# Three GLA state products in one run: the middle one moves to a PSUM bank of its own

### Which function is being tuned?

```python
kv = jnp.einsum('bhncd,bhncv->bhndv', kc * jnp.exp(total - cum), vc)
decay = jnp.exp(total[:, :, :, 0, :])

def step(s, inp):
    dec, kv_n = inp
    return dec[..., None] * s + kv_n, s

s0 = jnp.zeros((bsz, GLA_HEADS, GLA_DK, GLA_DV), f32)
_, s_prev = lax.scan(step, s0, (jnp.moveaxis(decay, 2, 0), jnp.moveaxis(kv, 2, 0)))
o = o + jnp.einsum('bhncd,bhndv->bhncv', q_dec, jnp.moveaxis(s_prev, 0, 2))
```

### Which lines change?

The product on rows 64 to 127 is issued between the other two and without a wait, and it writes `B_Y` instead of the middle of `B_B`. The semaphore `kvs_ready` is raised once in a pass instead of twice, after the last of the three. In a layer's last pass TensorE first waits until VectorE has made its sixth `y_mul`. VectorE reads the second sum from `B_Y`.

```diff
                         pe.wait_ge(vs_ready, it + 1)
+                        if last:
+                            pe.wait_ge(hf_ready, l * 32 + (16 + 5 + 1))
                         mm(ps[:, B_B, 0:P], probt[0:64, 0, :], vs[0:64, 0, :], start=True, stop=True)
+                        mm(ps[:, B_Y, 0:P], probt[64:128, 0, :], vs[64:128, 0, :], start=True, stop=True)
                         mm(ps[:, B_B, 2 * P:3 * P], probt[0:64, 1, :], vs[0:64, 1, :], start=True,
-                           stop=True).then_inc(kvs_ready, 1)
-
-                    def gla_states2():
-                        pe.wait_ge(kvs_ready, it * 2 + 1)
-                        mm(ps[:, B_B, P:2 * P], probt[64:128, 0, :], vs[64:128, 0, :], start=True,
                            stop=True).then_inc(kvs_ready, 1)
...
-                             17: [mla_turn], 20: [mla_out], 22: [gla_scores], 25: [gla_states, gla_states2],
+                             17: [mla_turn], 20: [mla_out], 22: [gla_scores], 25: [gla_states],
...
                     def gla_state():
-                        dve.wait_ge(kvs_ready, it * 2 + 2)
+                        dve.wait_ge(kvs_ready, it + 1)
                         own.do(V.tensor_copy(st[:, 0, :], ps[:, B_B, 0:P]))
...
-                                                          in1=ps[:, B_B, P * c:P * c + P], op0=ALU.mult, op1=ALU.add)
+                                                          in1=ps[:, B_Y, 0:P] if c == 1 else ps[:, B_B, 2 * P:3 * P],
+                                                          op0=ALU.mult, op1=ALU.add)
```

### What did one profiled run look like?

How to read it: one execution, slowest core, us unless ns; L and a number is a source line. 1 busy time by engine, 2 the same in 40 slices (tenths; PEclk the granted TensorE clock), 3 DMA queues, 4 the chain that set the end, 5 groups by cost and what they waited for, 6 DMA issues and landing times. The chain is left out here.

```text
span 2861.7 us, 55833 instructions
## 1 busy us (share of the span) xinstructions
PE 2796.1 (98%) x16152; PEld 2408.0 (84%) x16152; DVE 1993.0 (70%) x3284; ACT 1571.7 (55%) x2812; POOL 746.3 (26%) x813
## 2 busy tenths in 40 slices
PE   6999999999999999999989999999999999999997
PEld 4888888888888888888878888888888888888886
DVE  8899999755565567555588999986565555855555
ACT  5555555655565565444455555555565555644443
POOL 3255554300001023111134555551011000311111
PEclk9999999999999999999999999999999999999998
DMA  6765656655555546766646565655555555566675
GB/s 224 253 184 174 183 175 183 179 159 163 165 160 168 162 148 205 217 208 210 207 142 209 176 182 176 185 171 178 165 160 167 162 158 156 169 210 216 210 210 174
DMA packets 276412, 522.65 MB, mean 183 GB/s; under 512 B 30912, under 2 KB 33872, under 8 KB 275280
## 3 DMA queue, kind: packets, MB, share of 16 engines
q1 hardware_dynamic: 257360, 477.13, 55.4%
q10 hardware_dynamic: 18944, 44.18, 4.8%
HBM read 508.60 MB, written 16.78 MB: 184 GB/s over the span
## 5 line engine op out<-in xcount | busy, mean ns | idle before, releaser
L294 PE MATMUL ps<-hb,w 128*128 128x512 f32 x5824 | 2047.7, 395 | 7.3 <-POOL hb L1542 6.1
L973 DVE TENSOR_TENSOR w<-raw,w 128x512 fp32r<-128x512 f32 x1760 | 1293.9, 742 | 774.3 <-ACT w L590 767.1
L590 ACT ACTIVATE w<-raw 128x512 fp32r<-128x512 f32 x1760 | 1093.4, 629 | 1026.4 <-PE ps L294 1021.4
L293 PE MATMUL ps<-hb,w 128*128 128x256 f32 x5690 | 1622.0, 285 | 5.7 <-DVE w L973 4.6
L294 PEld LDWEIGHTS ps<-hb,w 128*128 128x128 f32 x5824 | 1091.7, 188 | 249.3 <-issue 6.7
L293 PEld LDWEIGHTS ps<-hb,w 128*128 128x128 f32 x5690 | 1074.7, 189 | 45.9 <-issue 21.0
L294 PE MATMUL ps<-gl,w 128*128 128x512 f32 x640 | 226.5, 395 | 0.0
L1693 POOL TENSOR_TENSOR nf<-zb 128x256 f32 (+1 forms) x60 | 51.9, 864 | 537.2 <-DVE zb L1480 531.7
L294 PE MATMUL ps<-w,hb 128*128 128x512 f32 x512 | 179.1, 393 | 0.0
L293 PE MATMUL ps<-gl,w 128*128 128x256 f32 x560 | 156.7, 280 | 0.0
L1546 POOL TENSOR_TENSOR sx<-yl 128x256 f32<-128x256 f32 x16 | 15.6, 974 | 504.2 <-DVE yl L1346 504.2
(11 more groups left out here) (299 smaller groups left out, 2471.2 us busy)
## 6 DMA issues: line engine op xcount, KB each, us to landing
raw<-in_w SPq DMA_DIRECT2D x1763, 256.0 KB, 2.7
mlaw<-in_mlaw ACTq DMA_DIRECT2D x16, 768.0 KB, 4.2
mlaw<-in_mlaw ACTq DMA_DIRECT2D x16, 512.0 KB, 3.5
gate<-xres ACTq DMA_DIRECT2D x32, 256.0 KB, 4.4
xres<-zb ACTq DMA_DIRECT2D x32, 256.0 KB, 3.7
zb<-in_x SPq DMA_DIRECT2D x8, 512.0 KB, 7.3
xres<-in_x SPq DMA_DIRECT2D x4, 1024.0 KB, 6.8
s5w<-in_s5w ACTq DMA_DIRECT2D x16, 256.0 KB, 2.7
```

The lines of the kernel that those rows point to most:

```text
L293: mm(acc[:, T:], a_lo, m_hi, start=False, stop=False, skip_group_check=True)
L294: last = mm(acc, a_hi, m_both, start=(k == 0), stop=(k == nk - 1), skip_group_check=True)
L590: A(w2[:, d, :, 0, :], raw[:, s, :, :], ACT.Copy).then_inc(hi_ready, 1)
L973: V.tensor_tensor(w2[:, d, :, 1, :], raw[:, s, :, :], w2[:, d, :, 0, :].bitcast(F), ALU.subtract).then_inc(w2_ready, 1)
```

### What were the times without the change?

| what | value |
|---|---|
| median of 3 runs | 2862.64 us (2861.88 to 2863.42) |
| the profiled execution, its own time | 2863.51 us |
| its span in the profile | 2861.7 us |
| TensorE (PE) busy | 2796.1 us, 98% |
| VectorE (DVE) busy | 1993.0 us, 70% |
| ScalarE (ACT) busy | 1571.7 us, 55% |
| granted TensorE clock, mean | 0.994 of full speed |

### What was expected?

TensorE was taken to bound the kernel. The stretch's 0.33, 0.22 and 0.31 us make 0.86 instead of 1.18 us, saving 0.32 us sixteen times, stated as 5.2 us; forecast 2857.3 us, range 2854.8 to 2860.6 us.

### Did it help?

About level: a run takes 0.33% less time than it did.

| what | before | after |
|---|---|---|
| median | 2862.65 us (8 runs, 2861.88 to 2863.42) | 2853.23 us (8 runs, 2851.47 to 2854.75) |
| ratio, after to before | | 0.9967 [0.9958, 0.9977] |
| span in the profile | 2861.7 us | 2850.8 us |
| start of the first state product to the next chunk's first matmul | 1.18 us | 0.63 us |

The change takes 9.42 us from the median, 0.33%. The range forecast, 2854.8 to 2860.6 us, does not hold the time.

The account below looks back on a forecast made before the run.

Parts of the forecast that it names:

- TensorE bounds the stretch, and what leaves its stream leaves the end: Whole kernel: TensorE is busy 98% of the span and ScalarE waits for it, so time saved there shortens the end, sixteen times.
- The wait costs 0.32 us each time, 0.22 of a late start and 0.10 of a restart, although the trace books only 0.25 us of idle time: Before the third state product: removing the semaphore wait saves 0.32 us, sixteen times, stated as 5.2 us.
- Alternating row groups costs no drain: Between the state products: changing row groups needs no restart, judged by L326's eight passes of 256 columns in 1.13 us.
- The strongest way to slower: Each row-group change drains like the 0.25 us wait: 0.5 against 0.32 us saved, about 2865.5 us; slower by over 0.2%: 0.03.
- The product on rows 64 to 127 follows at pace (0.22): Among the three state products: the one on rows 64 to 127 takes 0.22 us after L500's 0.33 us.
- some 0.1 us more: In the three state products: possible extra gain each time if the row groups overlap, about 0.1 us.
- The new bank and the new wait are free: VectorE's reads move bank at the same size; the last head's new wait should be met, VectorE working chunks ahead.

### Why was the prediction wrong?

The main cause of the 9.42 us is that TensorE spends 0.54 us less on the three state products, sixteen times: it no longer waits for two of them before the third (0.32 to 0.34 us), and the product on rows 64 to 127 runs at the same time as one on rows 0 to 63 (0.21 to 0.23 us). Four kernels that form a square show the two parts. The entries are the time from the first state product to the next chunk's first matmul, with the median beside it:

| | one after the other | two row groups side by side |
|---|---|---|
| with the wait | 1.18 us, 2862.65 us (kernel before) | 0.97 to 0.98 us, 2859.52 us |
| without the wait | 0.86 us, 2857.03 us (all on rows 0 to 63) | 0.63 to 0.64 us, 2853.23 us (changed kernel) |

Taking the wait away saves 0.32 us in the left column and 0.34 us in the right one. Letting the product on rows 64 to 127 run beside one on rows 0 to 63 saves 0.21 us in the upper line and 0.22 to 0.23 us in the lower one. Each is paid sixteen times, so about 5 us come from the wait and about 3.5 us from the second row group. The two add up; neither needs the other. The kernel before also has another bank and another order than the three others; with its second sum moved to the new bank it still needed 1.18 us (1.25 in the two passes where this takes a wait more), and with the product on rows 64 to 127 issued last instead of second the changed kernel still needed 0.64 us.

- **TensorE bounds the stretch, and what leaves its stream leaves the end.** Right. Sixteen times 0.54 us, 8.7 us by the traces, came out as 9.42 us of the median.
- **The wait costs 0.32 us each time, 0.22 of a late start and 0.10 of a restart, although the trace books only 0.25 us of idle time.** Right, and it was shown alone: with the wait gone and all three products on the same rows they took the 0.86 us that was forecast, and the kernel 2857.03 us, where 2857.3 was predicted. The late start has its place in the trace of the kernel before: the signal of the second product issued (its raise of `kvs_ready`) comes 0.29 us after its last pass has started, and the third product starts 0.04 us later, 0.33 us in place of the 0.11 us from pass to pass without a wait.
- **Alternating row groups costs no drain.** Right. The strongest way to slower, two drains of 0.25 us, did not appear: the trace after books no idle time before the product on rows 64 to 127, nor before the one behind it.
- **"The product on rows 64 to 127 follows at pace (0.22)."** This is the step that failed. The sum gave that product two passes of its own in the stream, and set overlap aside as a possible "some 0.1 us more", outside the sum and at half of its size. In the trace after, both its passes start within 0.01 us of those of the product on rows 0 to 63, so it takes no time of its own. The term was 0.22 us too high, which makes 3.5 us over sixteen passes: 2857.3 less 3.5 is 2853.8 us, 0.6 us from the measured time. A slip in the sum is smaller: sixteen times 0.32 us is 5.1 us, not the 5.2 us that it states, and the forecast of 2857.3 us takes off 5.3.
- **The new bank and the new wait are free.** Right: with the bank and that wait alone the kernel took 2862.84 us. There the wait, standing between the products, cost 0.07 us in each of the two last passes; in the changed kernel it stands before them, and those two passes show the same 0.64 us as the others.

The Trainium skill, page "TensorE: Matmul & The Clock Gate", Part 3, "The mechanism", says that products in different row groups run concurrently, with starts about 4 ns apart. The trace agrees as far as its 0.01 us reaches.

The overlap could have been read before the change. The S5 input products of the kernel before (L326) use two groups of 32 rows in turn, and write two banks. The prediction read them as eight passes in 1.13 us and took from it that changing rows costs nothing. The view had merged them. Cut to 0.07 us around their start, the timeline of the kernel before shows two of them:

```profile
116.46 0.48 PE L326 MATMUL ps<-us,s5w 32*128 32x256 f32 x2
```

And passes of the same 256 columns on all 128 rows, in the same trace, give the pace of passes that follow one another:

```profile
577.77 5.34 PE L443 MATMUL ps<-zb,mlaw 128*128 128x256 f32 x24
```

Each row spans from the first start to the last end. Less the last pass (0.38 us), 24 passes start over 4.96 us, 0.22 us from one to the next. The eight of L326 start over 0.75 us. By the trace's records they go in four pairs, at 116.46, 116.78, 116.99 and 117.21 us, and the two of a pair start within 0.01 us of each other: two passes in about the time of one.

What stays open: the median fell by 0.7 us more than the sixteen stretches give. The interval of the ratio, 6.6 to 12.0 us, holds their 8.7 us, and runs of one kernel differ by 1.5 to 4 us, so the rest may be no effect of the change. In the two profiled executions a part of the difference lies where the change does not reach: between 1525 and 1545 us TensorE waits for VectorE's weights for 1.2 us before and for 0.2 us after, and for 0.4 us in the kernel before with only its bank changed. With the product on rows 64 to 127 issued last, the median fell by 9.8 us where the stretches give 8.7; with the pair kept and the wait put back, by 3.1 where they give 3.3. Open too is how far the free product carries: in each of these runs the pair stood right behind a product on all 128 rows, where the two passes of one product start 0.21 us apart instead of 0.11. No run put such a pair into the middle of a row of small products; the four pairs of L326, on 32 rows, are the only evidence for that.

### What carries over to other kernels?

Price small products by distances from start to start, and look whether the ones beside them use other rows of the array: a product on rows 64 to 127 next to one on rows 0 to 63, in another bank and with no wait between, took no time of its own here. A wait of TensorE for its own results costs more than the idle time that the trace books to it (0.32 to 0.34 us against 0.25), since the two passes of the first product after it start 0.21 us apart instead of 0.11. Before a merged row of a timeline is taken as a sequence, cut the window until it shows how many instructions start together, and divide its span by the count.

### What did the runs show of the hardware?

- Two products on different halves of the rows start within 0.01 us of each other, although the first has two passes to make: the other half does not wait for the second of them.
- TensorE's products do not always start in the order of issue. With the product on rows 64 to 127 issued last, its two passes started at 625.99 and 626.20 us, and the product issued before it, on rows 0 to 63, only at 626.30; all sixteen passes show it so.
- The signals of these two products do not show the same. Both raise `kvs_ready`, and the trace has it raised at 626.70 and 626.74 us. The first comes 0.29 us after the last pass of the product on rows 0 to 63 started, a delay of 0.29 to 0.30 us being that of every such signal in the other runs; the product on rows 64 to 127, whose last pass had started 0.21 us sooner, raised nothing before it. So the signals seem to have come in the order of issue, in all sixteen passes; the records do not name the sender, which is inferred from the delay.
- The Trainium skill, the same part of the page "TensorE: Matmul & The Clock Gate", says that matmuls start and end in program order. The starts in that run differ from it, and there the measurement decides; its signals agree with it as far as they can be told apart.
- The Trainium skill, page "TensorEngine Tiling (Array Packing)", "Restrictions and Gotchas", says that different row tiles cannot access the same PSUM bank at the same time. No run here put both into one bank without a wait, so whether the own bank is needed was not tried.
